# Bias rows loaded a tile sooner, a tanh gate, a store in four parts, and the mixers' sums half a tile later

### What is the reference?

```python
def conv_module(u, conv_w, conv_b, ln_g, ln_b):
    a, gt = jnp.split(u, 2, axis=-1)
    h = a * jax.nn.sigmoid(gt)
    h = causal_dwconv(h, conv_w, conv_b)
    return jax.nn.silu(layernorm(h, ln_g, ln_b))
...
    scores = scores + bias[None, :, None, :, :]
    scores = jnp.where(valid[None, None, :, None, :], scores, NEG_INF)
    p = jax.nn.softmax(scores, axis=-1).astype(v.dtype)
...
def rmsnorm_2(x, g):
    xf = x.astype(jnp.float32)
    ms = jnp.mean(xf * xf, axis=-1, keepdims=True)
    return (xf * lax.rsqrt(ms + NORM_EPS)).astype(x.dtype) * g
```

### Which lines change?

In the gate stage of the first block VectorE serves the first half tile's attention before it splits the next weight tile. The gate is computed as a/2 times (1 + tanh(g/2)): both halves are scaled by 0.5 as they are joined, ScalarE takes tanh in place of the sigmoid, and one VectorE instruction adds 1 and multiplies. Bias rows are loaded one weight tile sooner in both blocks. The store of the second block's bias rows is cut into four DMAs of 8 rows, issued ahead of tile 0 and at tiles 8, 16 and 22 of the second block's projection, and each group's first load waits for its own part. The mixers' sums stand after the first half of the following tile, and TensorE waits for the variance just before the next product with the values.

```diff
--- before.py
+++ after.py
@@ -308,6 +308,10 @@
 
     return [u for u in range(end) if tick_half(u) == 2 * n + half]
 
+
+STORED_FOR = [0, 8, 32, 40]
+STORED_ROWS = [SECOND_UNITS[u]["row"] for u in STORED_FOR]
+STORED_AT = {8: 1, 16: 2, 22: 3}
 
 MIX_STEP = {"b": 38, "d": 41, "a": 44, "c": 49}
 MIX_OUT = {"b": 28, "d": 36, "a": 44, "c": 52}
@@ -433,7 +437,7 @@
                  "probs_ready", "probs_transposed", "probs_copied", "pv_ready", "head_out", "centered",
                  "conv_in", "conv_done", "dve_step", "merged_ready", "taps_done",
                  "silu_done", "pairs_read", "hidden_hi", "hidden_lo", "last_hidden_hi", "last_hidden_lo", "ada_done", "bias_rows", "bias_rows_copied",
-                 "bias_rows_stored", "gd_hi", "gd_lo", "gd_sums", "gd_sigmoid", "gd_turned", "gd_ready", "cmp_in", "cmp_hi", "cmp_lo",
+                 "gd_hi", "gd_lo", "gd_sums", "gd_sigmoid", "gd_turned", "gd_ready", "cmp_in", "cmp_hi", "cmp_lo",
                  "cmp_gelu", "cmp_tanh", "cmp_gelu_turned", "cmp_gelu_copied", "cmp_out", "cmp_ready", "cv_silu", "router_ready",
                  "router_sums", "logits_scaled", "router_sigmoid", "router_turned", "one_hot", "group_counts", "group_ids", "ident_r_set",
                  "tokens_turned", "tokens_copied", "perms_ready", "perms_turned", "perms_copied",
@@ -446,6 +450,7 @@
                  "raw_hi", "raw_lo", "half_out"]
         W = {n: sem(n) for n in names}
         pieces_landed = [[sem(f"piece{k}_{p}_landed") for p in range(4)] for k in range(2)]
+        bias_rows_stored = [sem(f"bias_rows_stored{i}") for i in range(4)]
         bias_landed = [sem(f"bias_landed{i}") for i in range(2)]
         ada_landed = [sem(f"ada_landed{i}") for i in range(3)]
 
@@ -602,9 +607,9 @@
             load_tiles(36, BASE["glu"] + 4)
             for n in range(4, 24):
                 load_tile(Tile(BASE["glu"] + n))
-                if n == 6:
+                if n == 5:
                     sp.wait_ge(W["masks_set"], 1)
-                for u in local_ticks(n - 6, 0, len(LOCAL_UNITS)) + local_ticks(n - 6, 1, len(LOCAL_UNITS)):
+                for u in local_ticks(n - 5, 0, len(LOCAL_UNITS)) + local_ticks(n - 5, 1, len(LOCAL_UNITS)):
                     load_bias(LOCAL_UNITS, u, 4, SC1)
             load_tiles(BASE["gates"] + 8, BASE["ffn"] + 4)
 
@@ -635,9 +640,9 @@
                 load_tile(Tile(f0 + 12 * (G1 - 1) + k))
             for n in range(len(SECOND)):
                 load_tile(Tile(BASE["two"] + n))
-                for u in ticks_at(n - 6, 0, N_UNITS) + ticks_at(n - 6, 1, N_UNITS):
-                    if u == 0:
-                        sp.wait_ge(W["bias_rows_stored"], 16)
+                for u in ticks_at(n - 5, 0, N_UNITS) + ticks_at(n - 5, 1, N_UNITS):
+                    if u in STORED_FOR:
+                        sp.wait_ge(bias_rows_stored[STORED_FOR.index(u)], 16)
                     load_bias(SECOND_UNITS, u, 20, SC2)
 
             sp.wait_ge(W["group_ids"], 1)
@@ -905,10 +910,11 @@
                 attend(LOCAL_UNITS, 4, SC1, local_ticks(n, 0, 19))
                 if n % 2 == 0:
                     act.wait_ge(W["conv_in"], n // 2 + 1)
-                nc.scalar.activation(pool[:, GLU + n % 4, :], lower_sums(t), ACT.Copy).then_inc(W["lower_copied"], 1)
+                nc.scalar.activation(pool[:, GLU + n % 4, :], lower_sums(t), ACT.Copy, scale=0.5)\
+                    .then_inc(W["lower_copied"], 1)
                 if n % 2 == 0:
                     act.wait_ge(emptied["D"], t.emptied("D"))
-                    nc.scalar.activation(pool[:, GLU + n % 4, :], pool[:, GLU + n % 4, :], ACT.Sigmoid)\
+                    nc.scalar.activation(pool[:, GLU + n % 4, :], pool[:, GLU + n % 4, :], ACT.Tanh)\
                         .then_inc(W["glu_done"], 1)
                 attend(LOCAL_UNITS, 4, SC1, local_ticks(n, 1, 19))
 
@@ -1097,8 +1103,14 @@
             act.wait_ge(used, BASE["two"])
             hi_shifted("norm1", PRE, mod[:, 0:16])
             act.wait_ge(W["bias_rows_copied"], 1)
-            act.dma_start(fbias_d, flat(ROWS, 2)[0:32, :].unsqueeze(1).to_broadcast([32, P, 512]))\
-                .then_inc(W["bias_rows_stored"], 16)
+
+            def store_rows(i):
+
+                r = STORED_ROWS[i]
+                act.dma_start(fbias_d[r:r + 8], flat(ROWS, 2)[r:r + 8, :].unsqueeze(1).to_broadcast([8, P, 512]))\
+                    .then_inc(bias_rows_stored[i], 16)
+
+            store_rows(0)
             act.wait_ge(L["gd"], 16)
             hflat = h_hi[:, :, :].rearrange("p c s -> p (c s)")
             nc.scalar.activation(hflat[:, 0:384], flat(GDRAW, 2)[:, 0:384], ACT.Copy).then_inc(W["gd_hi"], 1)
@@ -1132,8 +1144,13 @@
                 t = Tile(BASE["two"] + n)
                 if n == 2:
                     cmp_hi(0)
+                if n in STORED_AT:
+                    store_rows(STORED_AT[n])
                 if t.k + AHEAD < BASE["moe"]:
                     split(t + AHEAD)
+                if n == SECOND.index(("rows", K2 + 4, 1.0)):
+                    for stored in bias_rows_stored:
+                        act.wait_ge(stored, 16)
                 for m in "bdac":
                     if n == MIX_STEP[m] + 1:
                         std("mix" + m)
@@ -1622,7 +1639,7 @@
             def outs_before(units, u):
                 return sum(x.get("part") in (None, 2) for x in units[:u])
 
-            def attend(units, at, scratch, q0, k0, v0, outs, ticks=None):
+            def attend(units, at, scratch, q0, k0, v0, outs, ticks=None, root_of=()):
                 n = len(units)
                 for u in range(n + 4) if ticks is None else ticks:
                     if u < n:
@@ -1664,6 +1681,8 @@
                         v = u - 4
                         unit, slot = units[v], (at + v) % 2
                         pe.wait_ge(W["probs_copied"], at + v + 1)
+                        for root in root_of:
+                            pe.wait_ge(W["variance_ready"], root + 1)
                         part = unit.get("part")
                         if part in (None, 0):
                             wait(pe, W["head_out"], outs + outs_before(units, v))
@@ -1930,13 +1949,13 @@
 
             def second_ticks(n, half):
 
-                for m in "bdac":
-                    if n == MIX_STEP[m] + 1 and half == 0:
-                        pe.wait_ge(W["variance_ready"], NORM_AT["mix" + m] + 1)
+                root_of = [NORM_AT["mix" + m] for m in "bdac" if n == MIX_STEP[m] + 1]
                 for u in ticks_at(n, half, N_UNITS + 4):
                     if u in (0, 4, 8, 32, 40):
                         pe.wait_ge(emptied["A"], OWN[:BASE["two"] + {0: 9, 4: 12, 8: 18, 32: 30, 40: 42}[u]].count("A"))
-                    attend(SECOND_UNITS, 20, SC2, Q2, K2, V2, 20, [u])
+                    attend(SECOND_UNITS, 20, SC2, Q2, K2, V2, 20, [u], root_of)
+                for at in root_of:
+                    pe.wait_ge(W["variance_ready"], at + 1)
 
             def mix_sums(m):
 
@@ -1953,6 +1972,9 @@
                 if n in (5, 7):
                     gelu_turned(n // 7)
                 second_half(n, 0)
+                for m in "bdac":
+                    if n == MIX_STEP[m] + 1:
+                        mix_sums(m)
                 second_ticks(n, 0)
                 second_half(n, 1)
                 second_ticks(n, 1)
@@ -1967,9 +1989,6 @@
                     narrow_turned(24, GSIG).then_inc(W["gd_turned"], 1)
                     pe.wait_ge(W["gd_ready"], 1)
                     pe.wait_ge(W["cmp_ready"], 2)
-                for m in "bdac":
-                    if n == MIX_STEP[m]:
-                        mix_sums(m)
             def logits(part):
 
                 for c in part:
@@ -2564,16 +2583,16 @@
             nc.vector.memset(hp[:, :, 0:PAD], 0.0).then_inc(W["conv_in"], 2)
             for n in range(2 * HC):
                 t = Tile(BASE["glu"] + n)
+                attend(LOCAL_UNITS, 4, SC1, Q, local_ticks(n, 0, 20))
                 lo(t + AHEAD)
-                attend(LOCAL_UNITS, 4, SC1, Q, local_ticks(n, 0, 20))
                 dve.wait_ge(W["lower_copied"], 3 * HC + n + 1)
                 glu = pool[:, GLU + n % 4, :]
-                nc.vector.tensor_tensor(glu, psT[:, t.k % 2, 0:S], glu, ALU.add).then_inc(emptied["D"], 1)
+                join(psT[:, t.k % 2, 0:S], glu, 0.5)
                 if n % 2:
                     dve.wait_ge(emptied["D"], t.emptied("D"))
                     dve.wait_ge(W["glu_done"], n // 2 + 1)
-                    nc.vector.tensor_tensor(hp[:, n // 2, PAD:PAD + S], pool[:, GLU + n % 4 - 1, :],
-                                            pool[:, GLU + n % 4, :], ALU.mult).then_inc(W["conv_in"], 1)
+                    nc.vector.scalar_tensor_tensor(hp[:, n // 2, PAD:PAD + S], pool[:, GLU + n % 4 - 1, :], 1.0,
+                                                   pool[:, GLU + n % 4, :], ALU.add, ALU.mult).then_inc(W["conv_in"], 1)
```

(14 more changed lines are left out.)

### What does the profiler show before the change?

One profiled execution on the slowest core, in us unless ns is written; L12 is line 12 of the kernel. 1 busy time (PEld: TensorE's weight loads), 2 busy tenths in 40 slices (PEclk: granted clock), 3 DMA queues, 4 the chain that ended last, 5 costly groups with the idle time before them and its releaser, 6 DMA issues.

```text
span 2826.7 us, 44088 instructions
## 1 busy us (share of the span) xinstructions
PE 2780.3 (98%) x17138; PEld 2475.2 (88%) x17138; DVE 2201.0 (78%) x2756; ACT 1517.1 (54%) x1743; POOL 160.7 (6%) x227
## 2 busy tenths in 40 slices
PE   9999999999999999999999999999999999999998
PEld 9888888888888999999999989999898888787886
DVE  6875459999986899999999875555766777797887
ACT  5544564445655544444444464555545555566666
POOL 4000010000101000000000020111110000000000
PEclk9999999999999999999999999999999999999999
DMA  8765445555455688877888738444315777789985
GB/s 306 272 273 182 170 154 180 192 193 191 181 209 193 249 332 324 331 312 313 327 326 325 269 119 302 174 161 160 139 64 209 268 297 269 281 314 346 338 339 227
DMA packets 116107, 693.22 MB, mean 245 GB/s; under 512 B 14160, under 2 KB 27712, under 8 KB 35200
## 3 DMA queue, kind: packets, MB, share of 16 engines
q1 hardware_dynamic: 110384, 675.34, 63.4%
q10 hardware_dynamic: 4544, 11.00, 1.2%
q0 software_dynamic: 1040, 4.98, 0.5%
HBM read 680.79 MB, written 10.49 MB: 245 GB/s over the span
## 4 chain that ended last, share of the span: by engine, by line
PE 83%; DVE 8%; ACT 4%; issue 3%; DMA 2%; SPq 0%; POOL 0%; DVEq 0%; ACTq 0%; POOLq 0%
PE psT L1445 12%; PE psT L1432 9%; PE psT L1419 6%; PE psT L1420 6%; PE psT L1421 6%; PE psT L1450 6%; PE psT L1433 4%; DVE w_lo L2310 3%; PE psT L1562 3%; ACT w_hi L686 2%; PE psT L2076 2%; PE psT L2077 2%; PE psT L2078 2%; DMA raw<-tiles_dram 2%; PE psT L1564 2%
## 5 line engine op out<-in xcount | busy, mean ns | idle before, releaser
L2310 DVE TENSOR_TENSOR w_lo<-raw,w_hi 128x2048 fp32r<-128x2048 f32 x530 | 1214.4, 2298 | 331.8 <-ACT w_hi L686 328.4
L686 ACT ACTIVATE w_hi<-raw 128x2048 fp32r<-128x2048 f32 x530 | 1009.1, 1910 | 361.0 <-PE psT L1421 122.7
L1432 PE MATMUL psT<-a_both,w_hi 128*128 128x512 f32 x1440 | 507.7, 397 | 0.8 <-DVE pool L2528 0.8
L1445 PE MATMUL psT<-a_both,w_hi 128*128 128x512 f32 x1504 | 472.8, 396 | 0.8 <-DVE pool L2662 0.8
L1433 PE MATMUL psT<-a_both,w_lo 128*128 128x256 f32 x1440 | 401.4, 279 | 0.0
L1450 PEld LDWEIGHTS psT<-a_both,w_lo 128*128 128x128 f32 x1504 | 282.5, 188 | 66.8
L1432 PEld LDWEIGHTS psT<-a_both,w_hi 128*128 128x128 f32 x1440 | 270.9, 188 | 63.5 <-issue 1.1
L1450 PE MATMUL psT<-a_both,w_lo 128*128 128x256 f32 x1504 | 295.4, 278 | 0.0
L1433 PEld LDWEIGHTS psT<-a_both,w_lo 128*128 128x128 f32 x1440 | 271.9, 189 | 0.3
L1419 PE MATMUL psT<-a_both,w_hi 128*128 128x256 f32 x784 | 226.7, 289 | 4.9 <-DVE a_both L2381 2.4
L1445 PEld LDWEIGHTS psT<-a_both,w_hi 128*128 128x128 f32 x1504 | 229.1, 189 | 1.2 <-issue 1.1
(11 more groups left out here) (470 smaller groups left out, 5118.6 us busy)
## 6 DMA issues: line engine op xcount, KB each, us to landing
raw<-tiles_dram SPq DMA_DIRECT2D x531, 1024.0 KB, 5.5
pool<-ada_tiles_dram SPq DMA_DIRECT2D x96, 1024.0 KB, 4.9
bias_rows_dram<-pool ACTq DMA_DIRECT2D x1, 8192.0 KB, 56.8
pool<-bias_rows_dram SPq DMA_DIRECT2D x40, 128.0 KB, 4.4
raw<-tiles_dram SPq DMA_DIRECT2D x12, 256.0 KB, 6.8
pool<-bias_rows_dram SPq DMA_DIRECT2D x40, 64.0 KB, 4.5
pool<-x_dram ACTq DMA_DIRECT2D x1, 2048.0 KB, 11.6
pool<-crow_dram POOLq DMA_DIRECT2D x2, 1024.0 KB, 8.0
```

What stands on the lines that cost most here:

```text
L686: nc.scalar.activation(w_hi[:, t.k % SPL, :], raw[:, t.k % RAW, :], ACT.Copy).then_inc(hi_done, 1)
L1432: nc.tensor.matmul(dst.rearrange("p (h s) -> p h s", h=2), wh, a_both[:, :, a, :], start=first, stop=False)
L1445: nc.tensor.matmul(dst, w_hi[:, t.k % SPL, k * P:k * P + P], a_both[:, :, (k + at) % DC, :], start=k == 0, stop=False)
L2310: nc.vector.tensor_tensor(w_lo[:, t.k % SPL, :], raw[:, t.k % RAW, :], w_hi[:, t.k % SPL, :].bitcast(F32), ALU.subtract).then_inc(lo_done, 1)
```

### How long did it take before?

| what | value |
|---|---|
| time, median of 3 runs | 2824.34 us (2824.07 to 2828.66) |
| profiled execution, its own time | 2828.57 us |
| its span | 2826.7 us |
| TensorE busy | 2780.3 us (98%) |
| VectorE busy | 2201.0 us (78%) |
| ScalarE busy | 1517.1 us (54%) |
| GpSimd busy | 160.7 us (6%) |
| mean granted clock of TensorE | 0.996 |
| DMA | 693.22 MB, mean 245 GB/s |
| store of the bias rows, one DMA of 8192 KB | 56.8 us to landing |
| loads of weight tiles, 1024 KB each | 5.5 us to landing, median |

### What did the forecast say?

TensorE, 98% busy, was taken to set the time, so only its waits and clock dips could be won back: 7 + 5 + 4 = 16 us off 2824.3, taken as about 15, giving 2809 us, range 2803 to 2819.

### Did it help?

The kernel now needs 1.3% more time.

The changed kernel takes 2865.96 us (median of 5 runs, 2864.47 to 2867.91) against 2824.34 us in the same runs: 42 us slower by the two medians. The ratio on record is 1.013 with a 95% interval of 1.0117 to 1.0143, which stands for 33 to 40 us, and larger sets of runs put the kernel before at 2827 to 2828 us (see the experiments), so the loss is some 33 to 42 us. The profiled execution has a span of 2862.9 us, 36.2 us longer than the one of before.

What follows compares the result with a forecast made beforehand.

Steps and rivals of the forecast that it cites:

- a first part of 2 MB would be done after some 14 us: Start of second block: the first part ends when the tile load is about half through; the 8 MB store took 57 us.
- the tile load in question: Start of second block: load taking 10.24 us beside the 8 MB store, median 5.5; to land 3 to 4 us sooner.
- The later parts have many tiles of lead: Second block: the store's parts after the first are needed only many tiles later; no size given.
- late weight tiles behind three stores of 14 us each: Strongest contrary case: VectorE and ScalarE also deliver tiles late, new waits eat the gain, 2832 us; slower had chance 0.03.
- The gate stage: About 300 to 420 us, first block: TensorE's four waits and the slower clock after the longest are won back, about 7 us.
- the right waits: Gate stage: the product of probabilities and values waits four times, 5.8 us, for VectorE to copy the previous head out.
- the reason that the forecast gave: Gate stage: VectorE splits a weight tile (2.3 us) before the first half tile's attention; attention first ends the waits.
- ScalarE isn't what ends these waits: Gate stage: the tanh spares ScalarE pairs of table loads, but that is not what ends TensorE's waits of 5.8 us.
- The start of the second block: A smaller first store lets a tile load land sooner, ending TensorE's 3.9 us wait and clock dip; 4 to 5.6 us.
- The clock's dip that was counted on top: Start of second block: 5 us at a granted clock of 0.66 behind TensorE's 3.9 us wait.
- The mixers' sums: Half a tile later, waits of 2.2 us for squares, 2.1 for heads and a 1.7 us clock dip end; net about 4.
- 1 to 2 us in all: Mixers: cost of awaiting the variance sooner behind the sums, at most 0.5 us at each of four mixers.

### Why was the prediction wrong?

The main cause of the measured loss of some 40 us is the store in four parts, and in it the placing of the rows in SBUF. Each 2 MB part reads 8 neighbouring partitions and takes 42 to 46 us, where the whole 8 MB take 55, and the loads beside it come late. With the one store put back, and all else as changed, the kernel took 2824.6 us against 2827.8 before; with only the four parts put into the kernel before it took 2897.2; with the same four parts reading every fourth partition it took 2824.1, and a packet of 2 KB took 84 ns in place of 293.

**The step that failed** was the duration of a part. The forecast took "a first part of 2 MB would be done after some 14 us", a quarter of 57 us, as if the rate of a store stayed the same whatever rows it reads. In the runs the rate went by the partitions that were read: about 50 GB/s from 8 neighbouring partitions, 103 from 16, 205 from 32 or from 8 that lie four apart. With 45.7 us the first part still ran when the tile load in question started, and that load took 19.4 us and not the hoped 6 to 7; TensorE's wait for it went from 3.9 to 9.6 us.

**"The later parts have many tiles of lead"** failed for the same reason, and in a way that the forecast had not looked at. It named late weight tiles behind three stores of 14 us each as the risk, with 2832 us. While the parts ran the other loads were late too: the median tile load between 1680 and 1900 us went from 4.9 to 13.7 us, and three small loads of bias rows on the chain of work took over 17 us. VectorE, which had waited 0.2 us for such loads before, waited 38.9 us. These waits stand in the attention's chain, and TensorE waited 27.6 us behind them. In tiles of the second block, set against the kernel with the whole store: 8.4 us lost in tile 5, 2.4 in tile 16, 16.6 in tiles 19 and 20, 7.2 in tile 25 and 5.6 in tile 27, together 40 of the 40.4 us.

**The gate stage was forecast at 7 us: the right waits ended, but the reason that the forecast gave isn't what ended them.** 8.4 to 8.8 us were won up to its end. "ScalarE isn't what ends these waits" was wrong or at least not supported: with VectorE's old order put back only 0.5 us of the 5.8 returned, while 12 of 13 table loads of 1.28 us had gone with the tanh, and in the kernel before VectorE waited 55.8 us there for ScalarE's high parts. The tanh alone was not tried. And 5.5 us of the gain were given back, a step that the forecast didn't have: the 52 tiles behind the stage took 5.65 us each in place of 5.55, without a wait and at a granted clock of 1.00. With a pause of 1.3 us ahead of them they took 5.55 us, and the kernel with the rows spread went from 0.999 to 0.9979 of the kernel before.

**The start of the second block was forecast at 4 to 5.6 us, from a tile load that lands sooner and a wait of 3.9 us that ends with it.** With quick parts (the rows spread) the wait was still 2.4 us, and with the one 8 MB store put back it was 2.3 us. So 1.5 us of the wait went, and they went without a smaller store; which other part of the change took them wasn't tried. What was left of the wait came from VectorE's own splits of weight tiles, which the forecast had as a step of the chain and not as its next limit. The clock's dip that was counted on top came or stayed away behind the same wait, by luck as far as the runs tell: with the rows spread the clock stayed at 1.00 and the tile took 5.63 us in place of 8.67, half of it by the wait and half by the dip; with the whole store it fell behind the same wait, and the tile took 6.68 us.

**The mixers' sums were forecast at 4 us net and brought 0.9.** In three steps 5.0 us were won (0.8 in tile 39, 4.0 in tile 42, 0.2 in tile 45), by waits that ended and the clock's dip in tile 42. The "1 to 2 us in all" for the variance that is awaited sooner was no more than one wait of 0.5 us, in tile 50. The step that failed is a term that the forecast did not have: TensorE now waits four times, 4.0 us in all (0.8, 1.4, 1.6 and 0.2 in tiles 43, 45, 47 and 48), for VectorE to copy a head out. With it tiles 43, 47, 48 and 50 took 4.0 us longer together, and tile 45 kept 0.2 us of the 1.6 that had been waited there before. VectorE now stands until mid-tile for the sums and serves the attention later; that this order is the reason was not tried by itself.

What the whole change without its store brought was thus 3 us (2824.6 against 2827.8), not 15, and the store cost 40.

### What carries over to other kernels?

The time of a DMA is not its bytes over a common rate: before one is cut into parts, see which partitions each part reads. Here a part over 8 neighbouring partitions took three quarters of the time of the whole and more, and the loads beside it came late; with the rows laid out so that each part is spread it cost nothing. A cut along another dimension was not tried. And before a smaller transfer is counted as a gain, see what ends the wait next: here quick parts gained nothing over the one store. Where a wait is taken away, measure the tiles behind the stage too, since the gain may be given back there.

### What did the runs show of the hardware?

- An SBUF-to-HBM store read about 25 to 26 GB/s from each group of four neighbouring partitions, in four layouts, with 8 or with 16 packets in flight. A packet of 2048 bytes took 84 ns with about one in flight on a group, 149 ns with two and 295 ns with nearly four.
- Beside the slow parts the 1 MB loads went from 4.9 to 13.7 us at the median, while the DMA engines were only some two thirds busy. The 8 KB packets of these loads took 309 ns at the median with a store beside them and without, so the time went between the packets. That the engines held by slow packets are what they waited for fits this, but isn't shown: the traces have no record by engine.
- The granted clock did not always fall behind the same wait: after 2.3 to 2.4 us at the start of the second block it stayed at 1.00 in two kernels and fell to 1.2 GHz in a third, which cost 1.4 us.
- TensorE has two steady rhythms in the same sequence of loads and products, 5.55 and 5.65 us a tile, at the full granted clock and without a wait. The slower one held for 52 tiles, and it didn't set in where a pause of 1.3 us stood ahead of them. The reason stays open.
